# One exponential of 2,048 columns for both attention steps of a beat

## The diff under test

The two score tensors become halves of one tensor of four banks. In beats of two steps (sample and neighbour tiles) one activation reads all four banks, waits for the scores of both steps, writes both probability tiles and counts its semaphore up by two. In prompt tiles, with beats of one step, the exponentials stay as they were. The code of the other engines isn't changed.

```diff
-    S = [nc.alloc_psum_tensor("S%d" % i, [128, 1024], F32) for i in range(2)]
+    SS = nc.alloc_psum_tensor("S", [128, 2048], F32)
+    S = [SS[:, i * 1024:(i + 1) * 1024] for i in range(2)]
...
             for i0 in range(0, N + lag, beat):
-                for i in range(i0, i0 + beat):
+                if beat == 2 and i0 < N:
+                    x = a0 + i0
+                    w.wait_ge("p_s", x + 2)
+                    if x >= 4:
+                        w.wait_ge("av", x - 2)
+                    e.activation(out=pTf[:, (x % 4) * 1024:(x % 4) * 1024 + 2048].rearrange("p (m c) -> p m c", m=4)[:, :, 0:2 * Tq],
+                                 in_=SS[:, :].rearrange("p (m c) -> p m c", m=4)[:, :, 0:2 * Tq], func=AF.Exp, scale=0.125).then_inc(sem["pT"], 2)
+                for i in range(i0, i0 + beat if beat == 1 else i0):
                     if i < N:
                         x = a0 + i
                         w.wait_ge("p_s", x + 1)
...
                 if f:
-                    while done < due(t, i):
+                    while done < due(t, i0 + beat - 1):
                         next(f)
                         done += 1
```

## What the kernel has to compute

```python
def one_block(qi):
    s = jnp.einsum("bqhmd,bkhmd->bhmqk", qi, k).astype(jnp.float32) * scale
    p = jax.nn.softmax(s, axis=-1)
    a = p[:, :, 0] - lam * p[:, :, 1]
    return jnp.einsum("bhqk,bkhe->bqhe", a.astype(v.dtype), v)
...
merged = sigmoid(ga) * (a @ w_a) + sigmoid(gb) * (b @ w_b)
...
x = x + g2 * rmsnorm(conv_ffn(h))      # gated FFN with a convolution of width 3
```

## The kernel as it stood

| what | value |
|---|---|
| time, median of 3 runs | 3373.65 us (3349.98 to 3624.41) |
| the profiled execution | 3336.89 us |
| its span, slowest core (all cores) | 3335.1 us (3292.6 to 3335.1) |
| TensorE busy, matmuls | 2777.3 us (83%) |
| ScalarE busy | 1935.2 us (58%) |
| VectorE busy | 1510.1 us (45%) |
| exponentials, line 901 | 1222.8 us, 1328 of them |
| TensorE before scores (line 490), waiting for an exponential | 89.4 us |
| ScalarE before exponentials, waiting for scores | 275.6 us |

### One profiled run, no edit

The page is one execution under the profiler, slowest core; times in us unless marked ns, Lnnn a source line. Parts: engine busy times, 40 slices in busy tenths (PEclk is TensorE's granted clock), DMA queues, the critical chain, the costliest instruction groups (busy, mean ns, idle before and its releaser), DMA issues.

```text
span 3335.1 us, 70484 instructions; the slowest of 8 cores (3292.6 to 3335.1 us)
## 1 busy us (share of the span) xinstructions
PE 2777.3 (83%) x24034; PEld 1558.0 (47%) x24388; DVE 1510.1 (45%) x3734; ACT 1935.2 (58%) x2881; POOL 539.5 (16%) x1084
## 2 busy tenths in 40 slices
PE   2577786875876899989799979789998799996998
PEld 1333333332454555554555544555554455552443
DVE  1433436437423555225555225545224555223865
ACT  1333333232274788763788762888873788871643
POOL 2233322113101100012100012001012111011111
PEclk9799997985988999999899999899999999998999
DMA  9887778596666323244233244223246223324453
GB/s 174 233 178 165 165 188 198 152 196 163 195 236 236 106 99 126 105 153 170 100 109 125 97 159 166 104 96 119 86 130 216 102 98 120 103 103 158 162 187 120
DMA packets 134014, 491.67 MB, mean 147 GB/s; under 512 B 16064, under 2 KB 43200, under 8 KB 106944
## 3 DMA queue, kind: packets, MB, share of 16 engines
q1 hardware_dynamic: 129488, 439.43, 39.4%
q0 software_dynamic: 4176, 47.71, 9.3%
HBM read 468.33 MB, written 88.75 MB: 167 GB/s over the span
## 4 chain that ended last, share of the span: by engine, by line
PE 60%; DVE 10%; issue 9%; DMA 8%; ACT 7%; POOL 3%; SPq 2%; DVEq 0%; ACTq 0%; POOLq 0%
PE B L511 15%; PE S L490 9%; PE B L589 8%; PE S L359 6%; PE B L359 6%; DMA xb<-xs 5%; PE B L661 4%; ACT pTf L901 4%; PE B L365 3%; PE S L365 3%; DMA ring<-Wscr 2%; ACT junk L750 1%; PE B L646 1%; PE S L646 1%; POOL st L1549 1%
## 5 line engine op out<-in xcount | busy, mean ns | idle before, releaser
L901 ACT ACTIVATE pTf<-S 128x1024 bf16<-128x1024 f32 (+1 forms) x1328 | 1222.8, 977 | 279.0 <-PE S L490 275.6
L511 PE MATMUL B<-KV,pTf 128*128 128x129 bf16 x10048 | 715.5, 224 | 13.5 <-DVE uv L1210 6.2
L511 PEld LDWEIGHTS B<-KV,pTf 128*128 128x128 bf16 x10048 | 594.4, 99 | 158.7 <-issue 152.4
L490 PE MATMUL S<-qT,KV 64*128 64x256 bf16 (+1 forms) x5312 | 444.1, 272 | 112.5 <-ACT pTf L901 89.4
L589 PE MATMUL B<-h2f,ring 128*128 128x512 bf16 x1578 | 403.3, 381 | 29.6 <-DVE z L1369 20.2
L490 PEld LDWEIGHTS S<-qT,KV 64*128 64x128 bf16 x5312 | 187.9, 95 | 415.0 <-issue 383.7
L1547 POOL TENSOR_SCALAR st<-st 128x1 f32<-128x1 f32 x356 | 91.8, 258 | 1557.5 <-DVE ov L1269 1282.2
L750 ACT ACTIVATE junk<-xb 128x1024 bf16<-128x1024 f32 x82 | 86.6, 1056 | 305.7 <-DMA xb<-xs 227.7
L1549 POOL TENSOR_TENSOR st<-st,mhalf 128x1 f32<-128x1 f32 x356 | 223.7, 628 | 53.8 <-POOL st L1547 1.8
L589 PEld LDWEIGHTS B<-h2f,ring 128*128 128x128 bf16 x1752 | 157.1, 98 | 152.3 <-issue 24.2
L359 PE MATMUL B<-hT,ring 128*128 128x512 bf16 (+1 forms) x910 | 195.3, 373 | 37.1 <-DMA ring<-Wscr 29.5
(11 more groups left out here) (192 smaller groups left out, 3368.5 us busy)
## 6 DMA issues: line engine op xcount, KB each, us to landing
ring<-Wscr SPq DMA_DIRECT2D x182, 1024.0 KB, 5.9
KV<-Vscr SPq DMA_DIRECT2D x120, 390.0 KB, 4.1
KV<-Kscr SPq DMA_DIRECT2D x120, 384.0 KB, 3.3
xb<-xs SPq DMA_DIRECT2D x66, 512.0 KB, 9.5
Wscr<-w_t POOLq DMA_DIRECT2D x27, 1024.0 KB, 13.6
X1scr<-xb SPq DMA_DIRECT2D x24, 512.0 KB, 9.0
xb<-X1scr SPq DMA_DIRECT2D x24, 512.0 KB, 8.2
Vscr<-KV SPq DMA_DIRECT2D x9, 1040.0 KB, 15.2
```

The costliest lines, as they stand in the source:

```text
L490: j = e.matmul(out=PB[2 * P + mm][:, kt * Tq:(kt + 1) * Tq], lhsT=K[r, c0 + kt * 128:c0 + kt * 128 + 128], rhs=qT[r, h, a * Tq:(a + 1) * T ...
L511: j = e.matmul(out=PB[4 + s][:, mm * 129:(mm + 1) * 129], lhsT=pT[(a0 + i) % 4][:, mm, kt * Tq + s * 128:kt * Tq + s * 128 + 128], rhs=V, ...
L901: e.activation(out=pT[x % 4][:, :, 0:2 * Tq], in_=S[x % 2][:, :].rearrange("p (m c) -> p m c", m=2)[:, :, 0:2 * Tq], func=AF.Exp, scale=0. ...
```

## A guess before measuring

TensorE was taken to bound the usual beat before, a strict scores-exponential chain after. Sample tiles 155 us plus neighbour tile 45, about 200, less 30, added to 3,350 gave 3,520 us, range 3,430 to 3,600.

## Timing with the edit

New time over old: 1.0607, so slower.

| | before | after |
|---|---|---|
| time, median | 3361.84 us (3349.98 to 3373.65, 3 runs; a fourth, 3624.41, left out) | 3565.8 us (3557.51 to 3574.66, 4 runs) |
| ratio after to before | | 1.0607 (95%: 1.0548 to 1.0666) |
| span of the profiled run, slowest core | 3335.1 us | 3572.8 us |
| ScalarE busy | 1935.2 us | 1916.9 us |
| ScalarE before the sample and neighbour exponentials, waiting for scores | 275.6 us (with the prompts' 32) | 470.2 us |

Some executions of most versions here show the cores of one half of the chip, or of both, at a lower granted clock and take some per cent longer; medians and ratios leave them out, and the one trace taken in such an execution (the merged exponential with an eighth left out) is read on core 0, where the clock in the tile was 0.99 as in the other traces.

What follows compares the result with a forecast made beforehand.

Steps and rivals of the forecast that it cites:

- TensorE is the fuller engine before: Samples' attention, unmerged kernel: TensorE sets the usual beat, repeating in 2.42 us; ScalarE does not end it.
- The strict chain of 2.81 us: Merged sample beat runs serially: scores 0.61, handover 0.21, exponential 1.80, handover back 0.19, about 2.81 us.
- The saving by the merge: ScalarE, sample and neighbour beats: merging saves one fixed part per beat, about 0.16 us (0.14 us of saving on 648 beats).
- The sum over the sample tiles, 155 us: Sample tiles: mean beat rises from 2.63 to near 2.90 us, 0.27 x 576 = 155 us lost.
- The neighbour tile, 45 us: Neighbour tile, 72 beats: each grows from 1.14 to about 1.8 us, some 45 us more.
- Taking 30 us off: Sample and neighbour tiles: 30 us subtracted from the 200 us loss for beats that already wait on something else.
- The strongest way to the other side: ScalarE's 0.6 us fillers slip beside the scores, saving pays for lost overlap: about 3,350 us; faster 0.03, within 2% 0.09.

## Looking back

### Why the prediction was right, and where its terms were off

The forecast was 3,520 us (3,430 to 3,600), slower with 0.88, and the kernel takes 3565.8 us, 6.1% more. The main cause is the lost overlap. With one exponential for both steps, scores, exponential and next scores form a serial loop of 2.79 us a beat; with two staggered exponentials TensorE ran a usual beat in 2.42 us. The direct evidence: with two exponentials again, but started only when both steps' scores were there and signalled only together, the kernel took 3588.1 us, ratio 1.068, slower even than merged. So the coupling costs, not the instruction.

- "TensorE is the fuller engine before": right. With an eighth of the exponentials left out, the kernel before lost only 20 us (3325.82 against 3345.68), while the merged kernel lost about 100 (3565.8 to 3461). In the chain of waits of 1,800 to 1,830 us before, ScalarE's exponentials hold 6.5%; after, in 1,900 to 1,915 us, 50.3% (over longer stretches, 1,700 to 1,900 before and 1,800 to 2,000 after, 5.4% and 56.6%):

```profile
by line: PE B L511 38.3%; PE B L589 30.9%; PE S L490 20.2%; ACT pTf L901 6.5%; issue 3.0%; PE B L461 0.7%; ACTq L57 0.3%; ACT tb L982 0.1%
```

```profile
by line: ACT pTf L901 50.3%; PE S L491 19.3%; PE B L590 11.7%; issue 9.2%; PE B L512 6.8%; ACT tb L990 3.4%; ACTq L57 1.1%
```

- The strict chain of 2.81 us in the sample tiles: measured 2.79, with the two errors inside it cancelling. The exponential took 1.88 us where 1.80 was forecast, and the two handovers about 0.15 and 0.14 where 0.21 and 0.19 were, so the close agreement is partly luck. The 0.21 was ScalarE's idle time before an exponential of the neighbour tile, which isn't the time from the scores' end to the exponential's start.
- The saving by the merge, put at 0.14 to 0.16 us a beat, was mis-sized: it is 0.06 (1.94 against 1.88). The slip was in a row of the neighbour tile, four exponentials of 512 columns in 2.27 us: they are two pairs, and about 0.1 us in which ScalarE waits for scores lies between them. The same tile has a pair alone:

```profile
1014.12 1.09 ACT L901 ACTIVATE pTf<-S 128x512 bf16<-128x512 f32 x2 [0.19 <-PE S L490]
```

A pair with 1,024 columns each takes 1.94 us, that is 0.85 us more for 1,024 more columns in all, and so 0.24 us of either pair isn't columns. A lone exponential of 1,024 columns lasts 1.023 us and one of 2,048 columns 1.877, so 1,024 columns cost 0.854 and the fixed part of a lone one is 0.17 us. Two in a row take 1.94, not 2.05, so 0.11 us of the second fixed part was hidden already, and only the remaining 0.06 could be saved. The Trainium skill (ScalarE: Activation LUTs, What ACT_TABLE_LOAD costs) puts the fixed part at 186 ns beside 0.833 ns a column, with about 93 ns of overlap between neighbours; an estimate from these figures is that a merge saves some 93 ns. The trace agrees on the form, with 0.834 ns a column and 170 ns, and has a smaller rest, 60 ns.
- The sum over the sample tiles, 155 us from a mean beat going from 2.63 to 2.90: measured 168 us, and the mean in the first sample tile went from 2.61 (373.9 / 143.5) to 2.93 (418.4 / 143).
- The neighbour tile, 45 us: measured 46, but by other terms. The mean beat went from 1.30 (92.7 / 71.5) to 1.95 us (138.5 / 71), where 1.14 and 1.8 were forecast. Both were about 0.15 too low, so the difference came out by luck, and a part of it is a lower TensorE clock that wasn't forecast (below).
- Taking 30 us off for beats that already wait on something else was the wrong step. The 2.90 was a mean that had such beats in it, so they were counted twice; the forecast loss of 200 us in the five tiles was measured as 214 on core 0, with nothing to take off. Without this step the forecast is 3,550.
- The strongest way to the other side, fillers of ScalarE slipping into the new gap and paying for the lost overlap: they do slip in (one of 0.60 us between two exponentials that are 0.91 us apart, after which ScalarE still waited 0.24 us for scores), and they pay nothing in such a beat, since the loop doesn't run through them. ScalarE is busy 18 us less in a kernel that is some 200 us slower.

How the loss divides: with two exponentials that only start late the kernel took 3462.72 us (ratio 1.031), and with two that are only signalled late 3480.0 us (one execution, 1.031 to 1.039). Each makes a beat of 2.63 us, and in the first sample tile they add 23.3 and 28.6 us to 373.9, the two together 53.1. Merging then gives 8.6 of that back and leaves the 44.5 us of the change. The kernel's semaphores set this: TensorE writes a score bank only when the exponential that reads it has been counted. With four score banks in use and one reader for all four, counted once at its end, there is no bank left to write while it reads. The Trainium skill (PSUM — Partial Sum Buffer, PSUM bank collisions raise a hardware error) says to guard PSUM by bank and quadrant, or simply by bank, because two engines must not be on the same one at once; no run here tries that. Whether scores could start in the banks that the long exponential has already read wasn't tried either.

### What to carry to other kernels

A merged instruction is also a merged wait and a merged signal. Before merging, write down the loop in which it will stand (producer, handover, instruction, handover back) and compare it with what the fuller engine needs per turn: here 2.79 us against 2.42 us, a loss of 0.37 us in the usual turn and 0.31 on average (44.5 us over 144), for 0.06 us of saved fixed cost. A long instruction over all buffers of a double buffer undoes the double buffering; merge where a second set of buffers stays free (not tried here), and price the saving by two instructions in a row, not by a lone one.

### What the runs showed of the hardware

The neighbour tile lost TensorE's clock. Before, TensorE ran through it with 81.2 of 92.7 us busy, and after the first microseconds the granted clock was 1.00 (2.4 GHz). After, it stands idle in part of every beat: the tile starts at 0.50 (1.2 GHz), the clock rises for some 14 us and falls back to 0.50 for the rest. Windows of TensorE before, and then after (stretch, length, busy and count, granted clock, DMA share, GB/s):

```profile
993.00:1013.00 20.00, 17.43 (x253) 1.00 0.60 184
```

```profile
952.00:972.00 20.00, 15.29 (x159) 0.50 0.46 161
972.00:992.00 20.00, 12.66 (x178) 0.84 0.49 160
992.00:1012.00 20.00, 16.49 (x169) 0.50 0.37 121
1012.00:1032.00 20.00, 16.10 (x164) 0.50 0.46 147
1032.00:1052.00 20.00, 16.27 (x166) 0.50 0.39 132
```

The price is seen inside one tile. At full clock the eight score matmuls took 0.41 us and the beat 1.74; at the lower one 0.61 and 1.94:

```profile
975.18 0.41 PE L491 MATMUL S<-qT,KV 64*128 64x128 bf16 x8 [0.86 <-ACT pTf L901]
...
976.92 0.41 PE L491 MATMUL S<-qT,KV 64*128 64x128 bf16 x8 [0.70 <-ACT pTf L901]
```

```profile
1021.39 0.61 PE L491 MATMUL S<-qT,KV 64*128 64x128 bf16 x8 [0.73 <-ACT pTf L901]
...
1023.33 0.61 PE L491 MATMUL S<-qT,KV 64*128 64x128 bf16 x8 [0.34 <-ACT pTf L901]
```

Estimated from these two beats, 0.2 us times some 60 of the 72 beats is 12 of the tile's 46 us. The sample tiles, whose value and FFN matmuls fill the time under the exponential, kept the clock at 0.99 in the first of them before and after. With two exponentials that only start late, or are only signalled late, the neighbour tile came up to the full clock: in its last quarter the granted clock was 0.94 to 1.00 on all eight cores, against 0.50 to 0.70 with the merged exponential and 0.50 to 0.59 with both couplings and two exponentials. So it took both couplings to hold the clock down. Idle time alone doesn't explain it: with the late signal alone TensorE was busy for 23.24 of 40 us in the middle of the tile, and the clock stayed at 1.00:

```profile
970.00:1010.00 40.00, 23.24 (x383) 1.00 0.48 157
```

What decides between the two stays open. Where the clock does follow, idle time in a beat costs more than itself.
